# Both mixing products of the attention block in three passes on split operands

## The diff under test

Branch a is now done for all f, then branch b for all f, both in three passes; so is the output product. ScalarE makes the hi parts of the heads and the weights, VectorE the lo parts of the heads, of the mix and of the second half of the output weights, GpSimd the lo parts of the branch weights and of the first half of the output weights. The hi and lo parts of branch a's weights are made within the attention. The mix is split as it is made. The output product begins with the four half blocks of n = 0 and 1 over the first half of the contraction. Since `y` now holds split operands, the residual comes from DRAM one row block at a time through two buffers, goes back to DRAM after the addition, and is loaded whole before the first down product. Buffers of the attention and of the feed-forward part move; the lo part of the first unit of feed-forward weights overwrites its raw copy, so unit 2 is loaded after the first gate and up product.

```diff
+        in_w2 = cutter(SL[2], 4096)
+        TA = in_w2(2048).rearrange("p (j q k) -> p j q k", j=4, q=2)
...
+        o_hi, o_lo = (over(f"o_{c}", 8192, F32R, base, 0) for c, base in (("hi", "w2"), ("lo", "w0")))
+        OO = [[by_k(a[:, x * 4096:x * 4096 + 4096]) for a in (o_hi, o_lo)] for x in range(2)]
+        br_raw = [SL[1], SL[0]]
+        BR = [[over("bra_hi", 4096, F32R, "y", 0), over("bra_lo", 4096, F32R, "xT", 4096)],
+              [over("brb_hi", 4096, F32R, "arena", 13312), over("brb_lo", 4096, F32R, "xT", 0)]]
...
+        mixT = by_k(take(8192))
+        MH, ML = by_k(over("mix_hi", 8192, F32R, "y", 0)), by_k(over("mix_lo", 8192, F32R, "arena", 0))
+        gt = [take(1024) for _ in range(4)]
         mb = take(1024)
...
+        yrow = [arena[:, 10240 + i * 1024:11264 + i * 1024] for i in range(2)]
...
+        wo_raw = [SL[1], slots[0]]
...
+        xs = [[MH[:, :, hf * 512:hf * 512 + 512], ML[:, :, hf * 512:hf * 512 + 512]] for hf in range(2)]
+        W0_hi = over("wt0_hi", 2048, F32R, "arena", 8192)
+        W_first = [W0_hi, over("wtf_lo", 2048, F32R, "arena", 13696)]
...
         def mix_order(mix1, turn, mix2, rms):
-            for f in range(8):
-                mix1(f)
+            for x_ in range(2):
+                for f in range(8):
+                    mix1(f, x_)
...
-            def mix1(f):
-                for x_, src, wt in ((0, oaT, SL[1]), (1, obT, SL[3])):
-                    pe.wait_ge([("aT", 4 * n + j) for n in range(8) for j in (1, 3)] if x_ == 0 else
-                               [("oT", step_of(n, hd)) for n in range(8) for hd in (3, 7)], ("d", "slab", x_))
-                    b = place_(pr, ("br", f, x_), ("mx", f, x_))
-                    for hf in range(2):
-                        for k in range(4):
-                            m = mm(b[:, hf * 512:hf * 512 + 512], wt[:, k * 1024 + f * 128:k * 1024 + f * 128 + 128],
-                                   src[:, k, hf * 512:hf * 512 + 512], k == 0, k == 3)
-                    m.then_inc(*did("br", f, x_))
+            def passes(o, l, r, c, d, first, last):
+                mm(o, l[0][:, c], r[0][:, d], first, False)
+                mm(o, l[0][:, c], r[1][:, d], False, False)
+                return mm(o, l[1][:, c], r[0][:, d], False, last)
+
+            def mix1(f, x_):
+                pe.wait_ge([("brl", x_, q) for q in range(8)])
+                b = place_(pr, ("br", f, x_), ("mx", f, x_))
+                for hf in range(2):
+                    for k in range(4):
+                        pe.wait_ge(("ol", x_, hf, k))
+                        m = passes(b[:, hf * 512:hf * 512 + 512], BR[x_], [a[:, k, :] for a in OO[x_]],
+                                   slice(k * 1024 + f * 128, k * 1024 + f * 128 + 128), slice(hf * 512, hf * 512 + 512), k == 0, k == 3)
+                m.then_inc(*did("br", f, x_))
+
+            def mix2_part(n, hf, s_):
+                b = bank[book.spot["m2", n, hf]]
+                for f in range(4 * s_, 4 * s_ + 4):
+                    pe.wait_ge(("mixl", f), ("wol", s_, f % 4))
+                    m = passes(b, [a[:, f, :] for a in (MH, ML)], WO[s_], slice(n * 128, (n + 1) * 128),
+                               slice((f % 4) * 1024 + hf * 512, (f % 4) * 1024 + hf * 512 + 512), f == 0, f == 7)
+                if s_:
+                    m.then_inc(*did("m2", n, hf))
 
             def mix2(n):
-                pe.wait_ge([("mix", f) for f in range(8)], ("d", "slab", 2), ("d", "slab", 3))
-                for hf in range(2):
-                    b = place_(ring, ("m2", n, hf), ("y3", n, hf))
-                    for f in range(8):
-                        wt = (SL[0], SL[2])[f // 4]
-                        m = mm(b, mixT[f][:, n * 128:(n + 1) * 128],
-                               wt[:, (f % 4) * 1024 + hf * 512:(f % 4) * 1024 + hf * 512 + 512], f == 0, f == 7)
-                    m.then_inc(*did("m2", n, hf))
+                some = [(0, 0), (0, 1), (1, 0), (1, 1)] if n == 0 else [(n, 0), (n, 1)] if n > 1 else []
+                if n == 0:
+                    for n_, hf in some:
+                        place_(ring, ("m2", n_, hf), ("y3", n_, hf))
+                        mix2_part(n_, hf, 0)
+                    for n_, hf in some:
+                        mix2_part(n_, hf, 1)
+                    return
+                for n_, hf in some:
+                    place_(ring, ("m2", n_, hf), ("y3", n_, hf))
+                    mix2_part(n_, hf, 0)
+                    mix2_part(n_, hf, 1)
...
             def gate_up(u, j):
                 low = j and j % 4 < 2 and j < FF_TILES - 1
...
                             pe.wait_ge([("xsl", hf, k, c0) for c0 in ((0,) if hf == 0 else (0, 384))])
-                            m = passes(b[:, h], [a[:, k * 256 + c:k * 256 + c + 128] for a in W[u % 3]],
+                            m = passes(b[:, h], [a[:, k * 256 + c:k * 256 + c + 128] for a in unit_parts(u)],
...
@@ -1705,6 +1740,13 @@
             def latent(k):
                 ac.wait_ge(("la", k), ("ra", k - 2) if k >= 2 else None)
                 act(lat[k % 2], at("la", k)[:, 0:128], ACT.Copy).then_inc(*did("lat", k))
+                if k >= 40 and k % 2 == 0 and k < 56:
+                    branch_high(0, (k - 40) // 2)
+
+            def branch_high(x, q):
+                c = slice(q * 512, q * 512 + 512)
+                ac.wait_ge(("d", "slab", x), ("topk", 3))
+                act(BR[x][0][:, c], br_raw[x][:, c], ACT.Copy).then_inc(*did("brh", x, q))
 
...
+            def heads_high(x):
+                for hf in range(2):
+                    for k in range(4):
+                        ac.wait_ge([("aT", 4 * n + j) for n in range(4 * hf, 4 * hf + 4) for j in (1, 3)] if x == 0 else
+                                   [("oT", step_of(n, hd)) for n in range(4 * hf, 4 * hf + 4) for hd in (3, 7)],
+                                   *(swa_done if x == 0 else attn_done))
+                        act(OO[x][0][:, k, hf * 512:hf * 512 + 512], (oaT, obT)[x][:, k, hf * 512:hf * 512 + 512], ACT.Copy
+                            ).then_inc(*did("oh", x, hf, k))
+
+            def out_high(s_, q, *free):
+                c = slice(q * 1024, q * 1024 + 1024)
+                ac.wait_ge(("d", "slab", 2 + s_), *free)
+                act(WO[s_][0][:, c], wo_raw[s_][:, c], ACT.Copy).then_inc(*did("woh", s_, q))
+
+            def mix1(f, x_):
+                if x_ == 0:
+                    if f == 0:
+                        heads_high(0)
+                        heads_high(1)
+                        for q in range(8):
+                            branch_high(1, q)
+                    return
+                if 2 <= f < 6:
+                    out_high(0, f - 2, ("br", 7, 0))
+                if f == 7:
+                    for q in range(2):
+                        out_high(1, q, ("br", 7, 1))
+                ac.wait_ge(("mix", f), ("br", 7, 0))
+                act(MH[:, f, :], mixT[:, f, :], ACT.Copy).then_inc(*did("mixh", f))
+                if f == 7:
+                    for q in range(2, 4):
+                        out_high(1, q, ("br", 7, 1))
 
             def mix2(n):
                 if n == 7:
-                    split_unit(0, ("mix", 7))
-                    split_x(0, 0, 512, ("br", 7, 1))
-
-            mix_order(skip, skip, mix2, rms)
+                    split_unit(0, ("mx", 7, 1))
+                    split_x(0, 0, 512, ("m2", 3, 1))
+
+            mix_order(mix1, skip, mix2, rms)
 
 
...
-            def mix1(f):
-                dv.wait_ge(("br", f, 0), ("gtl", f, 0))
-                stt(mixT[f], gt[f % 2][0], 1.0, pair("br", f, 0), ALU.add, ALU.mult).then_inc(*did("mx", f, 0))
+            def heads_low(x):
+                for hf in range(2):
+                    for k in range(4):
+                        c = (slice(None), k, slice(hf * 512, hf * 512 + 512))
+                        dv.wait_ge(("oh", x, hf, k))
+                        tt(OO[x][1][c], (oaT, obT)[x][c], OO[x][0][c].bitcast(F32), ALU.subtract).then_inc(*did("ol", x, hf, k))
+
+            def out_low(s_, q):
+                c = slice(q * 1024, q * 1024 + 1024)
+                dv.wait_ge(("woh", s_, q))
+                tt(WO[s_][1][:, c], wo_raw[s_][:, c], WO[s_][0][:, c].bitcast(F32), ALU.subtract).then_inc(*did("wol", s_, q))
+
+            def mix1(f, x_):
+                g_ = gt[(8 * x_ + f) % 4]
+                if f == x_ == 0:
+                    heads_low(0)
+                    heads_low(1)
+                if x_ == 0:
+                    dv.wait_ge(("br", f, 0), ("gtl", f, 0), *attn_done)
+                    stt(mixT[:, f, :], g_, 1.0, pair("br", f, 0), ALU.add, ALU.mult).then_inc(*did("mx", f, 0))
+                    return
                 dv.wait_ge(("br", f, 1), ("gtl", f, 1), ("mix", f - 1) if f else None)
-                stt(mb, gt[f % 2][1], 1.0, pair("br", f, 1), ALU.add, ALU.mult).then_inc(*did("mx", f, 1))
```

(149 more changed lines are left out.)

7 lines of the change are left out of this document (3 added, 4 removed).

## The computation

```python
o_a = sliding_window_sink_attention(aq, ak, av, sinks[l], bias_a)     # 1024 x 512
o_b = indexed_sparse_mla(q_abs, c_kv, iq, ik, iw, w_uv[l], bias_b)    # 1024 x 512
mixed = gate_a * (o_a @ w_branch_a[l]) + gate_b * (o_b @ w_branch_b[l])
h = h + mixed @ w_out[l]
hn = rms_norm(h, ffn_norm_g[l])
h = h + (jax.nn.silu(hn @ w_ffn_gate[l]) * (hn @ w_ffn_up[l])) @ w_ffn_down[l]
y = rms_norm(h, final_norm_g)
```

## The kernel as it stood

| | before |
|---|---|
| median of 3 runs | 3496.31 us (3493.8 to 3501.32) |
| span of the profiled execution | 3485.4 us |
| TensorE matmuls busy | 3322.3 us, 95% of the span |
| VectorE busy | 1627.4 us, 47% |
| ScalarE busy | 1115.7 us, 32% |
| GpSimd busy | 450.1 us, 13% |
| granted TensorE clock | 1.00 in the branch products and in the output product, 0.99 in the feed-forward part |

### Profiler output for the unedited kernel

How to read it: one execution, slowest core, us unless ns; L and a number is a source line. 1 busy time by engine, 2 the same in 40 slices (tenths; PEclk the granted TensorE clock), 3 DMA queues, 4 the chain that set the end, 5 groups by cost and what they waited for, 6 DMA issues and landing times.

```text
span 3485.4 us, 46770 instructions
## 1 busy us (share of the span) xinstructions
PE 3322.3 (95%) x19373; PEld 2536.6 (73%) x19373; DVE 1627.4 (47%) x3390; ACT 1115.7 (32%) x2259; POOL 450.1 (13%) x725
## 2 busy tenths in 40 slices
PE   8999999999999989999989999899999999999998
PEld 6776876777687657757757788778744688888886
DVE  3443444343344544544563898676521333333334
ACT  3442343244244323313353232566601311111112
POOL 0210011021011332202252132000000000000000
PEclk9999999999999999999999999999999999999999
DMA  2210100101010101101112132100040111111111
GB/s 100 74 38 11 39 25 25 37 25 38 12 43 14 49 16 39 47 13 43 55 63 74 37 104 86 47 19 19 35 171 0 43 49 49 49 49 49 49 49 49
DMA packets 40047, 159.64 MB, mean 46 GB/s; under 512 B 5271, under 2 KB 9977, under 8 KB 34330
## 3 DMA queue, kind: packets, MB, share of 16 engines
q1 hardware_dynamic: 39834, 156.65, 13.5%
HBM read 136.71 MB, written 19.92 MB: 45 GB/s over the span
## 4 chain that ended last, share of the span: by engine, by line
PE 86%; DVE 5%; ACT 4%; POOL 2%; issue 1%; DMA 1%; SPq 0%; POOLq 0%; DVEq 0%; ACTq 0%
PE pp L561 10%; PE pp L563 10%; PE pp L562 10%; PE pp L1201 7%; PE pp L1203 7%; PE pp L1202 7%; PE pp L731 6%; PE pp L1183 3%; PE pp L1173 3%; PE pp L889 3%; PE pp L1140 2%; PE pp L1124 2%; PE pp L661 1%; PE pp L691 1%; PE pp L675 1%
## 5 line engine op out<-in xcount | busy, mean ns | idle before, releaser
L561 PE MATMUL pp<-gx_hi,pw_hi 128*128 128x512 f32 x1504 | 616.1, 410 | 19.4 <-DVE pw_lo L1800 19.4
L563 PE MATMUL pp<-gx_hi,pw_lo 128*128 128x512 f32 x1504 | 593.8, 395 | 0.0
L562 PE MATMUL pp<-gx_lo,pw_hi 128*128 128x512 f32 x1504 | 593.2, 394 | 0.0
L561 PEld LDWEIGHTS pp<-gx_hi,pw_hi 128*128 128x128 f32 x1504 | 286.9, 191 | 84.5 <-DVE pw_lo L1800 20.2
L563 PEld LDWEIGHTS pp<-gx_hi,pw_lo 128*128 128x128 f32 x1504 | 286.4, 190 | 62.9
L562 PEld LDWEIGHTS pp<-gx_lo,pw_hi 128*128 128x128 f32 x1504 | 287.2, 191 | 55.2
L1201 PE MATMUL pp<-x_hi,wt_hi 128*128 128x512 f32 x704 | 274.1, 389 | 1.1 <-DVE x_lo L2390 1.1
L1202 PE MATMUL pp<-x_lo,wt_hi 128*128 128x512 f32 x704 | 273.9, 389 | 0.0
L1203 PE MATMUL pp<-x_hi,wt_lo 128*128 128x512 f32 x704 | 273.9, 389 | 0.0
L731 PE MATMUL pp<-xT,arena 128*128 128x512 f32 x512 | 233.8, 593 | 6.1 <-DVE arena L1979 6.1
L2432 DVE TENSOR_TENSOR arena<-arena,pp 128x1024 f32<-128x1024 f32 x22 | 26.9, 1221 | 370.5 <-ACT arena L1777 370.5
(11 more groups left out here) (452 smaller groups left out, 6103.4 us busy)
## 6 DMA issues: line engine op xcount, KB each, us to landing
arena<-in_tiles_dram SPq DMA_DIRECT2D x73, 512.0 KB, 3.6
arena<-in_units_dram SPq DMA_DIRECT2D x33, 1024.0 KB, 4.9
xT<-in_tiles_dram SPq DMA_DIRECT2D x27, 512.0 KB, 4.1
xT<-in_w_outs_dram SPq DMA_DIRECT2D x6, 2048.0 KB, 8.5
arena<-gates_scratch SPq DMA_DIRECT2D x16, 512.0 KB, 4.8
gates_scratch<-arena SPq DMA_DIRECT2D x11, 512.0 KB, 5.1
arena<-in_xT_dram SPq DMA_DIRECT2D x8, 512.0 KB, 7.8
y<-in_x_dram SPq DMA_DIRECT2D x1, 4096.0 KB, 14.2
```

The lines of the kernel that those rows point to most:

```text
L561: mm(b[:, hs], wh[:, c], X[0][:, k, hs], k == 0, False)
L562: mm(b[:, hs], wh[:, c], X[1][:, k, hs], False, False)
L563: m = mm(b[:, hs], wl[:, c], X[0][:, k, hs], False, k == 7)
```

## On the chip

Change in run time: -1.4%.

| | before | after |
|---|---|---|
| median, runs | 3495.06 us, 4 (3493.47 to 3501.32) | 3445.17 us, 4 (3438.09 to 3448.62) |
| ratio | | 0.986, 95% interval 0.9848 to 0.9873 |
| span of the profiled execution | 3485.4 us | 3436.4 us |
| TensorE matmuls busy | 3322.3 us | 3271.8 us |
| VectorE, ScalarE, GpSimd busy | 1627.4, 1115.7, 450.1 us | 1653.5, 1148.0, 479.9 us |

The kernel is 49.9 us faster by the medians, 49.0 us by the two spans. Both profiled executions were quick ones of their kernels (3436.4 us beside three other spans of 3443.0 to 3446.9 us for after). The forecast was 3454 us, 3448 to 3464.

The account below looks back on a forecast made before the run. TensorE was taken to bound the kernel where the change acts, busy 112.06 of 117 us in the branch products. Terms -45.5 + 2 - 2.1 + 2 + 1 = -42.6 us gave 3453.7 us, predicted as 3454 us, range 3448 to 3464.

Parts of the forecast that it names:

- TensorE saves 45.5 us on the chain: Both mixing stages: 256 fp32 products at 0.858 us, 219.6 us, become three passes each at 0.68 us, 174.1 us.
- The branch products start some 2 us after the attention: Head of the branch products: ScalarE copies the first piece (0.61 us), VectorE subtracts (0.68 us), then TensorE starts; 2 us added.
- The pieces that follow come fast enough: Branch products: later split pieces come every 0.6 us or so, faster than TensorE uses them up.
- The wait of 2.1 us for the branch b weights goes: Branch products: this weight wait disappears because branch b now comes 44 us later; 2.1 us saved.
- The last split is covered by 11 us of passes over the first half of the mix: Between the two mixing stages: 11 us of passes needing only the mix's first half cover the last splits.
- the sum over the waits: Mixing stages: the only wait taken off was that for the branch b weights, -2.1 us within the total of -42.6 us.
- The last residual addition costs 2 us: End of the output product: the last residual addition comes behind the feed-forward operand work on VectorE; 2 us more.
- Eight extra ScalarE copies in the attention cost 1 us: Inside the attention: eight added copies on ScalarE may cost 1 us.
- The residual through two rows and the later load of the second weight unit are covered: Residual rows go out and back within about 10 us and have 23; the second weight unit's load is covered.
- Passes at 0.35 us: Both mixing stages: weight loads not hidden, 269 us in place of 219.6, 3546 us; chance of slower by over 0.2%: 0.03.

## Afterwards

### Why the prediction was right or wrong

The direction and the main cause were forecast rightly; the time was not. The main cause of the gain is the form of the product in both mixing stages. One fp32 product of 128 x 128 by 128 x 512 takes 0.858 us and three fp32r passes on split operands take 0.68 us. 256 products make 45.5 us of the 49.9 us between the medians (3495.06 and 3445.17 us). With the passes alone taken back, in the otherwise changed kernel, the time was 3490.93 us, 0.9996 of before (95% interval 0.9984 to 1.0008), and the two stages were longer than in the changed kernel by 45.4 us once the waits are set apart.

The Trainium skill (FP8 and Floating Point Precision, TensorE Precision Notes) has true fp32 as four passes through the array. By that rule three passes are 0.75 of the price; the trace is near it, with 0.79.

The forecast was 3454 us (3448 to 3464), from a known 3496.31 us and a sum of -42.6 us; measured were 3445.17 us. Step by step:

- TensorE saves 45.5 us on the chain: right, 22.7 us in each stage by the traces.
- The branch products start some 2 us after the attention, for the first piece's copy and subtraction: right, 1.7 us after its end, where before they started 0.3 us ahead of it (+2.0). The pieces that follow come fast enough: right, no further wait on them is in the trace.
- The wait of 2.1 us for the branch b weights goes: right. With the branch order alone changed in the kernel before, it was gone too.
- The last split is covered by 11 us of passes over the first half of the mix: right. With the output product begun plainly, row block 0 over the whole contraction first, that stage took 5.3 us more: 3.7 of waiting and 1.6 of low clock.
- The step that failed is the sum over the waits. Before, TensorE waited 2.6 us between the two mixing stages for the last block of the mix (`PE pp L1183 <- DVE masks L2375: 2.6, 1, 2.6`). The sum has no term for this wait and gives no reason to leave it out; it took off only the 2.1 us for the weights. In the changed kernel nothing waits there, since its output product begins with passes that don't need that block. With this term the same sum is 45.2 us, 3451 us, 2.6 of the 8.5 us by which the forecast missed.
- The last residual addition costs 2 us ahead of the feed-forward part: 1.6 us.
- Eight extra ScalarE copies in the attention cost 1 us: 1.1 us, from executions nearly alike in clock. At the head of the mixing stage they cost far more: with them there the kernel took 3460.98 us.
- The residual through two rows and the later load of the second weight unit are covered: right, no wait on a residual row is in the trace (a row took 2.6 us out and 3.2 us in, as medians), and the feed-forward part took 737.0 us, before 736.9.
- Passes at 0.35 us, as the way to a slower kernel: no row stood behind this price, and they took 0.227 us.

The second failure is the range, which left no room for how far executions of one kernel lie apart. From the attention's start to the end, the first two traces differ by 45.8 us, and a second pair by 43.9 us. Either, taken from 3496.31 us, gives a time inside the range. The medians differ by 49.9 us (and by 48 us in a second comparison, 3494.2 to 3446.26 us), with 95% intervals for the ratio that reach from 0.9836 to 0.988. In between lies the leading part of the program, which the change leaves alone: it took 2183.5 and then 2191.3 us in two executions of the changed kernel, 2186.6 and 2195.9 us in two of the kernel before. The clock granted to TensorE goes with this: in the first 250 us it was 0.98 in the first profile of the changed kernel and 0.96 in that of the kernel before, and by then the first was some 6 us ahead.

Over whole executions the same shows. The span (from the first instruction to the last) is longer where the mean granted clock is lower, and at equal clock the two kernels differ by less than 49.9 us. Mean spans, with the number of executions:

| mean granted clock | before, us | changed, us | difference |
|---|---|---|---|
| 0.979 | 3497.1 (3) | 3451.6 (1) | 45.5 |
| 0.980 | 3495.5 (5) | 3447.9 (1) | 47.6 |
| 0.981 | 3491.5 (4) | 3445.4 (2) | 46.1 |
| 0.982 | 3487.7 (6) | 3442.1 (2) | 45.6 |
| 0.983 | 3487.7 (7) | 3438.6 (1) | 49.1 |

A straight line through all 35 spans with a listed clock (27 of before, 8 of the changed kernel), with one step between the kernels, puts the step at 46.7 us, with a 95% interval of 1.4 us to either side. So some 47 of the 49.9 us are the change's, and the rest is scatter. The base of the forecast was part of it: 3496.31 us was the median of three executions, and the mean of all 31 executions of the kernel before is 3492.8 us; that of the eight of the changed kernel is 3445.4 us. Of the miss of 8.5 us, 2.6 are the missing wait, 0.6 the other terms of the sum (45.8 in the traces against 45.2), and 5.3 the scatter of base and result. The lower bound, 48.3 us below the known time, had no room for it.

### What to carry to other kernels

Where TensorE is full and the operands must keep more than one rounded half, replace fp32 products by three passes on split operands and plan the splits like transfers: what opens the stage is made before it, what closes it is covered by products that don't need it. Before summing such a change, list every wait of the stretch in the trace of before and give each a term, also those between two stages, and widen the range by what unaltered programs differ by from one execution to the next (here 3486.2 to 3501.3 us over 31 executions of the kernel before). A median of three executions is a weak base for a saving of 1.3%. Don't put VectorE and GpSimd operations with two SBUF operands side by side where TensorE waits for one of them.

### What the runs showed of the hardware

GpSimd and VectorE slowed each other when both subtracted one operand in SBUF from another, in the kernel with branch a's hi copies moved to the head of the mixing stage. For 128 x 512, GpSimd took 1.27 us alone and 1.71 to 1.74 us beside VectorE, VectorE 0.68 us alone and 1.75 to 1.78 us beside GpSimd. Side by side, each engine finished one about every 1.70 us; alone, GpSimd's came every 1.22 us and VectorE's every 0.60, together 1.82. So two side by side took nearly as long as one after the other. The Trainium skill (SBUF — State Buffer, section SBUF: two separate sides) calls the port pair of the two an exclusive lock, which a VectorE operation with two SBUF inputs takes when it meets a GpSimd operation that reads SBUF. By that rule the two alternate, and the trace agrees, with one subtraction of each engine in every 1.70 us.

The granted clock fell to its lower level, 1.2 of 2.4 GHz, within executions and not at the same places. At the head of the mixing stage TensorE stood still for 1.9 us in each of the four executions that made the hi parts of branch a's weights within the attention. In the first of the changed kernel the clock stayed at 1.00 there; in the second it was 0.80 and 0.85 over the next two stretches of 5 us and the branch products took 88.8 in place of 87.2 us; in the one with the output product begun plainly it was 0.52 and 0.79, and they took 89.9 us. During a stand of 13 us it fell to 0.50, and the stage took 89.4 us. The second profiled execution of the changed kernel, in windows from 2520 us (columns: stretch and length; PE, PEld, DVE, ACT and POOL busy; granted clock, DMA share, GB/s):

```profile
2520.00:2525.00 5.00, 4.53 (x38) 4.06 (x36) 0.29 (x1) 2.43 (x9) 0.00 (x0) 1.00 0.00 0
2525.00:2530.00 5.00, 3.13 (x11) 2.44 (x11) 3.90 (x7) 5.00 (x11) 0.00 (x0) 0.80 0.72 262
2530.00:2535.00 5.00, 5.00 (x20) 4.06 (x19) 5.00 (x9) 3.86 (x8) 0.00 (x0) 0.85 0.97 410
```
